# A decoder block on eight cores: whole-row weight loads and a new order in the first tile, and the mixer's last rows through ScalarE and GpSimd in the second pass

### What is the reference?

```python
# x (8, 4096, 1024) f32; c (8, 1024) f32
mod = jax.nn.silu(c) @ w_ada + b_ada
sh1, sc1, g1, sh2, sc2, g2 = jnp.split(mod, 6, axis=-1)
h = layer_norm(x) * (1 + sc1) + sh1
a_val, a_gate, u_pool, gate_a, gate_b = split(h @ w_in)         # 512, 512, 512, 1024, 1024
ya = causal_dwconv(a_val * sigmoid(a_gate), w_dw_a, b_dw_a)     # 31 taps
ya = silu(layer_norm(ya, ln_a_g, ln_a_b)) @ w_pw_a
yb = grouped_matmul(causal_multiscale_pool(u_pool), w_pool) * pool_scale
mix = (sigmoid(gate_a) * ya + sigmoid(gate_b) * yb) @ w_out
x = layer_norm(2 ** 0.25 * x + g1 * mix, ln1_g, ln1_b)
h = layer_norm(x) * (1 + sc2) + sh2
v, gt = split(causal_dwconv(h @ w_up, w_dw_f, b_dw_f))          # 3 taps, 2 x 2816
x = layer_norm(2 ** 0.25 * x + g2 * ((gelu(gt) * v) @ w_down), ln2_g, ln2_b)
```

### What does the change do?

It has three parts. Weight loads of the first tile that were made of two halves (512 of each 1024 elements at a time) are single requests over whole rows. In the first tile, loads and small work change their order: the weights begin once the first block of rows has arrived; block 8 of the input weights goes ahead of the mixer weights, and all the rest follows at once; the second tile's rows are requested behind the second gate, its transposes stand behind the last gate, and its statistics are made later. In the second pass's first tile the mixer's last rows are normalised on ScalarE, one block every three chunks, then multiplied by the gain and added to the bias on GpSimd; VectorE keeps their statistics.

```diff
-    q_win = [sig("q_win%d" % m, 32) for m in range(14)]
+    q_win = [sig("q_win%d" % m, 16) for m in range(14)]
...
@@ SyncE
             if it == 0:
+                e.wait_ge(*t_g.at(0, 3))
                 for s in range(NSUB):
                     load_front(1, s)
-                e.wait_ge(*t_g.at(0, 3))
+                e.wait_ge(*a_xn.at(1, 0))
                 e.dma_start(out=g1b[:, :], in_=brow_d.broadcast_to([P, D])).then_inc(q_brow.sem, 16)
...
@@ TensorE
             branches(it, 5)
+            gate(it, 7)
             if it == 0:
                 transposes(1)
-            gate(it, 7)
...
@@ ScalarE, first pass
+                if it == 1 and c == 0:
+                    rstd0(2, 0)
...
-                if it == 0 and j == 3:
-                    for h in range(2):
-                        rstd0(1, h)
-                if it == 0 and j == 4:
-                    for s in range(NSUB):
+                if it == 0 and j in (4, 5):
+                    for s in (2 * j - 8, 2 * j - 7):
                         normalise(1, s)
-                if it == 0 and j == 6:
+                if it == 0 and j in (3, 4):
+                    rstd0(1, j - 3)
+                if it == 0 and j == 7:
                     modulate(1)
-                if it == 0 and j == 7:
-                    rstd0(2, 0)
-        norm_after = ((8, 10, 16, 18), (8, 10, 12, 14))
+        norm_after = ((7, 10, 16, 18), (8, 10, 12, 14))
...
@@ ScalarE, second pass
+                if it == 0 and n in (5, 8, 11, 14):
+                    s = n // 3 - 1
+                    e.activation(out=xr[s][:, :], in_=xr[s][:, :], func=AF.Identity, scale=rs1[:, s:s + 1],
+                                 bias=nb0[:, s:s + 1])._wait_ge(*v_nb0.at(nt, 0)).then_inc(a_hat.sem, 1)
-                if it == 0 and n == 13:
+                if it == 0 and n == 18:
                     rstd2(1, last - 1, nt)
...
@@ VectorE, first pass
+            if it == 0:
+                pool_out(it, 2)
             e.wait_ge(*a_ms.at(it, 2))
...
-            if it == 0:
-                pool_out(it, 2)
             for j in range(KC):
                 gate_products(it, j)
-                if it == 0 and j < 2:
-                    front_stats(1, 2 * j)
-                    front_stats(1, 2 * j + 1)
-                if it == 0 and j == 1:
+                if it == 0 and j == 0:
                     pool_out(it, 3)
-                if it == 0 and j == 3:
-                    for h in range(2):
-                        shift0(1, h)
-                if it == 0 and j in (5, 6):
-                    front_stats(2, j - 5)
+                if it == 0 and j in (3, 4):
+                    shift0(1, j - 3)
+                if it == 0 and j in (2, 3):
+                    front_stats(1, 2 * j - 4)
+                    front_stats(1, 2 * j - 3)
+                if it == 0 and j in (6, 7):
+                    front_stats(2, j - 6)
...
@@ VectorE, second pass
-                if it == 0 and n in (4, 6, 8, 10):
-                    mix_apply(last, n // 2 - 2)
-                if it == 0 and n in (5, 7, 9, 11):
-                    mix_stats(last, n // 2 - 2)
-                if it == 0 and n == 14:
+                if it == 0 and n == 4:
+                    e.scalar_tensor_tensor(out=nb0[:, :], in0=mv1[:, :, 0], scalar=-1.0, in1=rs1[:, :], op0=ALU.mult,
+                                           op1=ALU.mult)._wait_ge(*a_ln1.at(last, 1)).then_inc(v_nb0.sem, 1)
+                if it == 0 and n in (8, 11, 14, 17):
+                    e.wait_ge(*p_ap.at(0, 2 * (n // 3) - 3))
+                    mix_stats(last, n // 3 - 2)
+                if it == 0 and n == 19:
                     shift2(1, last - 1, nt)
...
@@ GpSimd, first pass
-        def load_halves(out, src, q):
-            for h in range(2):
-                e.dma_start(out=out.rearrange("p n k c -> p n (k c)")[:, :, 512 * h:512 * h + 512],
-                            in_=src.rearrange("p (n x) -> p n x", x=D)[:, :, 512 * h:512 * h + 512]).then_inc(q.sem, 16)
...
         def load_in(m):
-            load_halves(win[:, 2 * m:2 * m + 2, :, :], win_d[:, 2 * m * D:(2 * m + 2) * D], q_win[m])
+            e.dma_start(out=win[:, 2 * m:2 * m + 2, :, :].rearrange("p n k c -> p (n k c)"),
+                        in_=win_d[:, 2 * m * D:(2 * m + 2) * D]).then_inc(q_win[m].sem, 16)
...
+        e.wait_ge(q_xr[0].sem, 16)
         for h in range(2):
             load_ada(0, h, ada_a)
             load_ada(1, h, ada_b)
...
-                    load_halves(wpw[:, :, :].rearrange("p c (k d) -> p c k d", d=P), wpw_d, q_wpw)
+                    load_in(8)
+                    e.dma_start(out=wpw[:, :, :].rearrange("p c d -> p (c d)"), in_=wpw_d).then_inc(q_wpw.sem, 16)
                     e.dma_start(out=wpool[:, :], in_=wpool_d).then_inc(q_wpool.sem, 16)
-                    load_in(8)
-                if it == 0 and g == 2:
-                    for m in (9, 10, 11):
-                        load_in(m)
-                if it == 0 and g == 3:
-                    for m in (12, 13):
-                        load_in(m)
+                    for m in range(9, 14):
+                        load_in(m)
+                    e.wait_ge(*t_mod.at(2, 0))
+                    load_ada(2, 0, ada_a)
...
@@ GpSimd, second pass
+                if it == 0 and n in (6, 9, 12, 15):
+                    s = n // 3 - 2
+                    e.tensor_tensor(out=xr[s][:, :], in0=xr[s][:, :], in1=ln1[:, 0, :], op=ALU.mult)._wait_ge(
+                        *a_hat.at(0, s)).then_inc(p_ap.sem, 1)
+                if it == 0 and n in (7, 10, 13, 16):
+                    s = n // 3 - 2
+                    e.tensor_tensor(out=xr[s][:, :], in0=xr[s][:, :], in1=ln1[:, 1, :], op=ALU.add)._wait_ge(
+                        *p_ap.at(0, 2 * s)).then_inc(p_ap.sem, 1)
```

More of the change, by code:

```diff
@@ L185, in build_nc @@
     q_cols, q_ident, q_ln1, q_ln2 = sig("q_cols", 16), sig("q_ident", 16), sig("q_ln1", 32), sig("q_ln2", 32)
-    q_ada = [[sig("q_ada%d_%d" % (p, h), 32) for h in range(2 if p < 2 else 1)] for p in range(3)]
+    q_ada = [[sig("q_ada%d_%d" % (p, h), 16) for h in range(2 if p < 2 else 1)] for p in range(3)]
     q_rg = sig("q_rg", 16)
-    q_win = [sig("q_win%d" % m, 32) for m in range(14)]
-    q_wpw, q_wpool = sig("q_wpw", 32), sig("q_wpool", 16)
+    q_win = [sig("q_win%d" % m, 16) for m in range(14)]
+    q_wpw, q_wpool = sig("q_wpw", 16), sig("q_wpool", 16)
     q_cast = sig("q_cast", 16)
@@ L214, in build_nc @@
     a_ln1, a_ln2, a_ln0, a_lnf = sig("a_ln1", 2), sig("a_ln2", 2), sig("a_ln0", 4), sig("a_lnf", 8)
-    a_ht = sig("a_ht", 8)
+    a_ht, a_hat = sig("a_ht", 8), sig("a_hat", 4)
     a_mod, a_up, a_stash, a_gelu = sig("a_mod", 8), sig("a_up", 44), sig("a_stash", 44), sig("a_gelu", 22)
@@ L227, in build_nc @@
     p_set, p_head, p_win, p_fix = sig("p_set", 3), sig("p_head", 1), sig("p_win", 10), sig("p_fix", 8)
-    p_merge, p_carry, p_g, p_next = sig("p_merge", 8), sig("p_carry", 44), sig("p_g", 22), sig("p_next", 4)
+    p_merge, p_carry, p_g, p_next, p_ap = sig("p_merge", 8), sig("p_carry", 44), sig("p_g", 22), sig("p_next", 4), sig("p_ap", 8)
     def u_col(base, j, ch):
@@ L322, in store_x1 @@
             r0 = it * T + s * P
-            e.wait_ge(*v_ap.at(it, 2 * s + 1))
+            e.wait_ge(*(v_ap.at(it, 2 * s + 1) if it < last else p_ap.at(0, 2 * s + 1)))
             e.dma_start(out=x1_d[r0:r0 + P, :], in_=xr[s][:, :]).then_inc(q_x1[s].sem, 16)
@@ L517, in mod_half @@
         def mod_half(p, h, stage, b):
-            e.wait_ge(q_ada[p][h].sem, 32)
+            e.wait_ge(q_ada[p][h].sem, 16)
             for n in range(4):
@@ L524, in mod_rows @@
         def mod_rows(p, stage, pair):
-            e.wait_ge(q_ada[p][0].sem, 32)
+            e.wait_ge(q_ada[p][0].sem, 16)
             e.wait_ge(*v_rep.at(0, 0))
@@ L593, in gate @@
                 if it == 0:
-                    e.wait_ge(q_win[6 + j].sem, 32)
+                    e.wait_ge(q_win[6 + j].sem, 16)
                 proj(it, 12 + 2 * j + w, pair[w]).then_inc(t_g.sem, 1)
@@ L643, in tensor_program @@
                 if it == 0:
-                    e.wait_ge(q_win[c].sem, 32)
+                    e.wait_ge(q_win[c].sem, 16)
                 proj(it, 2 * c, pair[0], first=(c == 0)).then_inc(t_a1.sem, 1)
@@ L652, in tensor_program @@
                 if it == 0:
-                    e.wait_ge(q_win[4 + g // 2].sem, 32)
+                    e.wait_ge(q_win[4 + g // 2].sem, 16)
                 proj(it, 8 + g, pool_bank[g]).then_inc(t_p.sem, 1)
@@ L675, in tensor_program @@
             if it == 0:
-                e.wait_ge(q_wpw.sem, 32)
+                e.wait_ge(q_wpw.sem, 16)
                 e.wait_ge(q_wpool.sem, 16)
@@ L1256, in cast_ffn @@
             cast[0] += count
-        def load_halves(out, src, q):
-            for h in range(2):
-                e.dma_start(out=out.rearrange("p n k c -> p n (k c)")[:, :, 512 * h:512 * h + 512],
```

(7 more changed lines are left out.)

### Where does the old version spend its time?

How to read it: one execution, slowest core, us unless ns; L and a number is a source line. 1 busy time by engine, 2 the same in 40 slices (tenths; PEclk the granted TensorE clock), 3 DMA queues, 4 the chain that set the end, 5 groups by cost and what they waited for, 6 DMA issues and landing times.

```text
span 1684.4 us, 24494 instructions; the slowest of 8 cores (1668.5 to 1684.4 us)
## 1 busy us (share of the span) xinstructions
PE 1594.7 (95%) x8528; PEld 731.8 (43%) x8528; DVE 1236.9 (73%) x1765; ACT 857.3 (51%) x1581; POOL 534.0 (32%) x757
## 2 busy tenths in 40 slices
PE   1768999999999999998999999999999999999997
PEld 1324444444444444443344444444444444444443
DVE  2143786868686876788969779698697796986986
ACT  2236637272828282724627537447265385373560
POOL 4042332323233323422304405224134053152340
PEclk9789999999999999999999999999999999999999
DMA  9995765857575857987532222112222222222101
GB/s 161 168 188 123 193 144 128 169 130 180 119 180 114 188 115 174 204 216 172 179 84 76 75 88 88 39 75 88 63 77 83 70 71 64 88 88 63 63 1 63
DMA packets 114874, 196.07 MB, mean 116 GB/s; under 512 B 39920, under 2 KB 74992, under 8 KB 113648
## 3 DMA queue, kind: packets, MB, share of 16 engines
q1 hardware_dynamic: 90256, 151.77, 30.9%
q0 software_dynamic: 19888, 38.54, 15.4%
q10 hardware_dynamic: 4608, 4.20, 0.8%
HBM read 180.53 MB, written 56.13 MB: 141 GB/s over the span
## 4 chain that ended last, share of the span: by engine, by line
PE 83%; DMA 7%; DVE 6%; ACT 1%; issue 1%; POOL 1%; SPq 1%; DVEq 0%; ACTq 0%; POOLq 0%
PE ps L710 32%; PE ps L564 21%; PE ps L724 18%; PE ps L626 5%; DMA sb_win<-win 4%; PE ps L603 3%; PE ps L575 3%; PE ps L552 1%; DVE sb_xr L996 1%; DMA sb_xr<-x 1%; DVE sb_sc L1198 1%; DVE sb_st L971 1%; DMA glu<-sb_glu 1%; DVE sb_yg L1198 1%; PE ps L612 1%
## 5 line engine op out<-in xcount | busy, mean ns | idle before, releaser
L710 PE MATMUL ps<-sb_hT,sb_wup 128*128 128x512 bf16 x2816 | 615.5, 381 | 11.6 <-DVE sb_sc L1198 10.7
L710 PEld LDWEIGHTS ps<-sb_hT,sb_wup 128*128 128x128 bf16 x2816 | 276.3, 98 | 349.3 <-DVE sb_sc L1198 13.6
L564 PE MATMUL ps<-sb_hT,sb_win 128*128 128x512 bf16 x1792 | 402.3, 383 | 19.6 <-DMA sb_win<-win 15.2
L724 PE MATMUL ps<-sb_wdn,sb_gT 128*128 128x512 bf16 x1408 | 305.4, 379 | 0.5 <-POOL sb_gT L1376 0.5
L564 PEld LDWEIGHTS ps<-sb_hT,sb_win 128*128 128x128 bf16 x1792 | 176.5, 99 | 236.4 <-issue 24.5
L1376 POOL TENSOR_TENSOR sb_gT<-sb_yg,sb_sc 128x512 bf16<-128x512 f32 x176 | 224.9, 1279 | 82.9 <-ACT sb_yg L934 81.6
L724 PEld LDWEIGHTS ps<-sb_wdn,sb_gT 128*128 128x128 bf16 x1408 | 137.6, 98 | 167.0 <-issue 1.0
L948 ACT ACTIVATE sb_yg<-ps,sb_cols 128x512 f32<-128x512 f32 x176 | 138.0, 784 | 67.0 <-PE ps L710 66.7
L1365 POOL TENSOR_TENSOR sb_mg<-sb_sc 128x512 bf16<-128x512 f32 x64 | 105.6, 1652 | 165.7 <-DVE sb_sc L1047 165.6
L948 ACT ACTIVATE sb_sc<-ps,sb_cols 128x512 f32<-128x512 f32 x176 | 136.3, 775 | 41.3 <-PE ps L710 34.2
L934 ACT ACTIVATE sb_yg<-sb_yg 128x512 f32<-128x512 f32 x176 | 111.3, 632 | 77.2 <-POOL sb_yg L1385 39.4
(11 more groups left out here) (109 smaller groups left out, 1560.1 us busy)
## 6 DMA issues: line engine op xcount, KB each, us to landing
sb_xr<-x SPq DMA_DIRECT2D x64, 512.0 KB, 5.9
sb_xs<-x SPq DMA_DIRECT2D x60, 512.0 KB, 4.2
sb_taps<-glu SPq DMA_DIRECT2D x128, 135.0 KB, 5.5
x<-sb_xr SPq DMA_DIRECT2D x32, 512.0 KB, 3.9
out<-sb_xs SPq DMA_DIRECT2D x31, 512.0 KB, 2.6
wsc<-wff POOLq DMA_DIRECT2D x21, 512.0 KB, 6.6
sb_win<-win POOLq DMA_DIRECT2D x28, 256.0 KB, 38.3
sb_wup<-wsc SPq DMA_DIRECT2D x14, 512.0 KB, 10.4
```

What stands on the lines that cost most here:

```text
L564: mm = e.matmul(ps[:, b, :], lhsT=win[:, k, kc, :], rhs=hT[it % 2][:, kc, :], start=(kc == 0), stop=(kc == KC - 1))
L710: mm = e.matmul(ps[:, b, :], lhsT=wup[n][:, w, kc, :], rhs=hT[0][:, kc, :], start=(kc == 0), stop=(kc == KC - 1))
L724: mm = e.matmul(ps[:, b, :], lhsT=gT[:, n, s * P:(s + 1) * P], rhs=wdn[:, n, h * 512:(h + 1) * 512], start=(n == 0), stop=(n == NFF - 1))
```

### How fast was the old version?

| what | value |
|---|---|
| median of 3 runs | 1688.22 us |
| profiled execution, its own time | 1685.99 us |
| its span on the slowest core (core 5) | 1684.4 us |
| spans of the eight cores | 1668.5 to 1684.4 us |
| TensorE busy | 1594.7 us, 95% |
| VectorE busy | 1236.9 us, 73% |
| ScalarE busy | 857.3 us, 51% |
| GpSimd busy | 534.0 us, 32% |

### What was predicted before the run?

The prediction took TensorE, busy for 95% of the span, to set the time; gains of 10 + 4 + 11 = 25 us were to bring 1688 to 1663 us, with 1653 to 1676 in 8 of 10 cases.

### What happened to the run time?

The kernel needs nearly the same time, 0.37% less.

The changed kernel takes 1681.84 us (median of 4 runs, 1681.37 to 1682.27) against 1689.39 us for the kernel before (4 runs): a ratio of 0.9963, 95% interval 0.9946 to 0.9980, or 6 to 8 us off. The prediction was 1663 us.

A forecast was written before the change was run, and what follows sets the result against it.

The forecast's parts named there:

- TensorE sets the time, and only its idle stretches can be won.: Whole kernel: TensorE is busy for 95% of the span; the change acts on two of its idle stretches.
- 10 us from the first tile's order, 4 us from an earlier start.: First tile: gap, slow matmuls and slot wait make 18 us, 10 counted; plus 4 us for an earlier start.
- Some 8 us come back as shorter weight waits and later rows.: First tile: of 18 us, some 8 may return as shorter weight waits and later rows for the next tile.
- In the second pass 15 us are lost to VectorE, and 13.8 us of passes leave it.: Second pass's first tile: 17 chunks take 75.5 us instead of 60.2; four row blocks' passes, 13.8 us, leave VectorE.
- GpSimd's passes just fit.: Second pass's first tile: two GpSimd passes a block, 3.3 us each, 6.6 in three chunks' 10.6 us, beside three products.
- The down weights may give some back; I count 11 us.: Second pass's first tile: down-projection weights wait for the rows' statistics and may return some gain; 11 us counted.
- The strongest way to the other side: Late next-tile rows hold its transposes some 20 us, GpSimd's passes hold the products: no gain, 1694 us; slower 0.05.

### Why the prediction missed: faster, as forecast, but the second pass's part lost time

The main cause of the small gain is two waits that the change itself laid open in the second pass's first tile, 14.2 us together in the mean of the eight cores, where it saved some 8 us. Both hang on the fourth block of the mixer's last rows, which is finished later than before. In the kernel before, ScalarE was held back by VectorE and came to the normalisation of the next tile's third row block 91.1 us after the pass began (mean of eight cores), when its load had been requested at 74.8 us. Now ScalarE comes at 76.1 us, while the load, queued on SyncE behind the store of that fourth block, is requested at 81.8 us. ScalarE stands there 12.7 to 14.2 us on every core; TensorE's last chunk and the down projection's weights, which take the memory of the fourth block once its statistics are made, are late behind it. With those two loads (and the two small stores ahead of them) put in front of the stores, ScalarE's wait is gone, the stage is 11 us shorter (95.5 instead of 106.5 us to the down projection), and the ratio to the kernel before is 0.9883 instead of 0.9963 (0.9974 in a second group of runs): 0.8 to 0.9%, some 13 to 15 us given back, across groups of runs.

Point by point:

- *TensorE sets the time, and only its idle stretches can be won.* Right: the stage without a changed wait, the rest of the second pass, is the same (806.5 us in both kernels).
- *10 us from the first tile's order, 4 us from an earlier start.* The sum, 14, was right: the second tile's modulation rows start 15.2 us earlier, 7.0 of it from the earlier start. The cause was not as I had it, so the sum is partly luck. I gave the gap to the order of the requests; with the loads cut into halves of 512 elements again and the new order kept, the rows start at 152.4 us, against 140.3 to 140.7 with whole-row loads on the same chip and 154.1 in the kernel before. Whole-row loads carry 12 us. The kernel with halves waits 7.4 to 12.5 us for the mixer weights on seven of eight cores. What whole rows give in the old order was not run.
- *Some 8 us come back as shorter weight waits and later rows.* They do in part: TensorE stands 2.9 to 4.6 us ahead of the mixer's branch products, on two cores for the mixer's weights and on six for ScalarE. Another 2.8 us come between the start of the modulation rows and the second pass; 1.3 of it, in the mean, is the row of the gate (a wait of 2.2 us instead of 0.9), whose load now waits for the next tile's first normalisation.
- *In the second pass 15 us are lost to VectorE, and 13.8 us of passes leave it.* The load did leave: on core 2 TensorE ran nineteen chunks without a wait. The size was read from the slowest core, whose last mixer row came late: it took 107.6 us to its down projection, the other seven 98.1 to 100.2. Its waits for VectorE in the stretch read add up to 10.7 us, and the rest is matmuls that took longer than the 14.16 us for 64 that the sum went by; on core 4 the waits are 5.2 us. With a row block handled every two chunks instead of three the stage takes 92.1 us in the mean, 89.8 at best, so some 8 us of the 100.2 were to be had.
- *GpSimd's passes just fit.* They fit with room: 2.36 us and not 3.3. The 3.3 doubled a sum of the first pass; this stage's own products take 1.27 us for the same 512 elements. With a block each two chunks, which asks more of GpSimd in less time, the stage was shorter.
- *The down weights may give some back; I count 11 us.* This is the step that failed. I followed VectorE and GpSimd through the new order, and took 4 us off for the weights, but did not ask what ScalarE would meet at chunk 16 when it came there sooner, nor what a later fourth block would hold. The 11 us became a loss of 6.3: the wait ahead of the last chunk (4.0 to 9.4 us, mean 6.2) and a wait for the weights (6.8 to 9.5 us, mean 7.9). The first comes from ScalarE's standing: with ScalarE's normalisation put four and three chunks later it is gone, and the down projection starts 7.5 us sooner. The second does so only in part: in that kernel the weights are requested 11 us sooner and still waited for 4.8 to 13.3 us, while with the fourth block finished earlier, at one block each two chunks, that wait is 2.2 us at most.
- *The strongest way to the other side*, GpSimd's passes holding the products and late rows holding the transposes, did not come about: the transposes follow the last gate without a wait over 0.5 us on any core.

The Trainium skill's page "PSUM — Partial Sum Buffer", section "Engine vs sequencer instructions", says that the queues of ScalarE, VectorE and GpSimd are strict FIFO. The trace agrees: the 12.69 us for one row block held the next chunk's reading of PSUM, which needed nothing of that block. The Trainium skill's page "GPSIMD Engine Reference", section "4.1 Engine selection", puts a two-input elementwise operation on GpSimd at about twice VectorE's time. The trace agrees for one pass only: over 128 x 1,024 a pass took 2.36 us on GpSimd, 1.8 and 1.1 times the 1.28 and 2.18 us of the two passes on VectorE, each of which did a second operation besides.

What stays open: the kernel with the second pass's part undone and the changed kernel were not run side by side, so that part's cost of 0.5% (0.9910 against 0.9963) joins two groups of runs. Whether that part is a gain once the loads stand in front is not clear of noise either: side by side with the kernel that leaves it out, the stage is 7 us shorter (95.5 against 102.5), but the ratios, 0.9883 (0.9852 to 0.9915) and 0.9910 (0.9875 to 0.9944), are not apart. The last mixer row's late arrival on some cores, which makes the stage up to 10 us longer there, was not followed up.

### What carries over to other kernels?

When a slow engine is relieved, the others come sooner to every later item of their fixed order: walk each engine's program to the end of the stage and ask, for each wait, whether what it waits for comes sooner too. A load that a chunk-by-chunk engine will meet should not stand in a queue behind a store that depends on the last step of the same stage. Read what a stage can give from all cores, not from the one that happened to be the slowest.

### What did the runs show of the hardware that was not expected?

- Weight loads of f32 cast to bf16 gained from runs far above 2 KB. A run is a piece that is contiguous in memory. In the first tile the kernel with 2 KB runs read per row (512 elements) has its second tile's modulation rows at 152.4 us, with 8 to 32 KB runs at 140.3 to 140.7, same bytes and same order. The cut also doubles the number of requests, but GpSimd had issued the first batch by 25.8 us with the short runs (core 0), long before the first projection, at 52.4 us, had its weights; so for that batch it is not the issuing that was waited for. Over the whole kernel GpSimd's queue went from 19,888 to 7,792 packets for the same 38.54 MB, and its share of the DMA engines' time only from 15.4 to 14.6% (slowest cores of the kernels before and after).
- A wait of 8.77 us cost TensorE more than itself. The sixteen matmuls behind it took 5.50 us against 3.6 us elsewhere: the granted clock was 0.50 of full (1.2 GHz) from 820 to 824 us, where it had been 1.00 (2.4 GHz) from 760 to 810, with TensorE busy throughout.
